# The weighted sum of the last tile's v rows: from TensorE to VectorE

### What does this kernel compute?

```python
def block(t):                                   # 128 tokens
    ...                                         # product-key search
    idx = jnp.take_along_axis(cidx, pos, axis=-1)
    g = jax.nn.softmax(top, axis=-1)
    a = jax.nn.gelu(jnp.einsum('tpkd,td->tpk', u[idx], t).astype(jnp.float32), approximate=False)
    return jnp.einsum('tpk,tpkd->td', (g * a).astype(t.dtype), v[idx])

x = x + gt2 * peer_ffn(modulate(rms_norm(x, norm2[l]), sh2, sc2), ...)
return rms_norm(x, norm_f)                      # then the second block: dense layers
```

### What was edited?

The v rows of tile 3 are gathered as the u rows are: gather j brings, for each of the 128 tokens, the row of its j-th expert (a gather of kind "w"). VectorE multiplies the first such row by its weight, and then scales each further row and adds the running sum, writing the result into the row's own ring slot; the slot of a row is free when the next one has been added. TensorE turns the last slot's row instead of `ytok`. The turned indices of tile 3, its placed weights and its eviction by ScalarE go. The tick positions of the rows stay.

```diff
-        for j in range(P):
-            yield "v", 3, j
+        for j in range(HK):
+            yield "w", 3, j
...
                 if was is not None:
                     kind, t, j = ORDER[was]
-                    pool.wait_ge(dot_done if kind == "u" else v_used, t * P + j + 1)
+                    if kind == "w":
+                        pool.wait_ge(v_used, t * P + j + 2)
+                    else:
+                        pool.wait_ge(dot_done if kind == "u" else v_used, t * P + j + 1)
...
+                elif kind == "w":
+                    pool.nop(nofuse=True)
+                    pool.indirect_dma_start(row(n), None, io["v"], bass.IndirectOffsetOnAxis(idx[:, t, j:j + 1], 0)).then_inc(land[GATHERS[n][0]], 16)
...
             def turn_sum(t, half):
                 bank = sum_bank(t, half)
-                pe.wait_ge(y_out, t + 1)
+                if t == 3:
+                    pe.wait_ge(v_used, t * P + HK)
+                else:
+                    pe.wait_ge(y_out, t + 1)
+                summed = row(TURN["w", 3, HK - 1]) if t == 3 else ytok
...
-                for t in (2, 3):
-                    for j in range(0, P, GROUPS):
-                        yield sum_at(t, j + GROUPS - 1)
-                        sum_rows(t, range(j, j + GROUPS))
+                for j in range(0, P, GROUPS):
+                    yield sum_at(2, j + GROUPS - 1)
+                    sum_rows(2, range(j, j + GROUPS))
...
-                for r in range(1, ROUNDS):
-                    if r >= 2:
-                        yield sum_at(3, (r - 1) * TOKENS - 1) + STEP
-                    place_weights(3, r)
-                    if r == 4:
-                        square(2)
-                yield SUMMED[1] + STEP
-                leave(3)
+                yield sum_at(3, SUM_AT[1] + TOKENS)
+                square(2)
...
+            def add_row(j):
+                n = TURN["w", 3, j]
+                if j == 0:
+                    dve.wait_ge(wgt_done, TT)
+                    dve.wait_ge(v_used, 3 * P)
+                landed_row(dve, n)
+                if j == 0:
+                    dve.tensor_scalar(row(n), row(n), wgt[:, 1, 0:1], None, ALU.mult).then_inc(v_used, 1)
+                else:
+                    dve.wait_ge(v_used, 3 * P + j)
+                    dve.scalar_tensor_tensor(row(n), row(n), wgt[:, 1, j:j + 1], row(TURN["w", 3, j - 1]), ALU.mult, ALU.add).then_inc(v_used, 1)
...
+                for j in range(HK):
+                    yield sum_at(3, j)
+                    add_row(j)
...
-                    token_indices(3)
```

More of the change, by code:

```diff
@@ L1499, in sum_at @@
     def sum_at(t, j):
-        return used_at("v", t, j) + (2 * STEP if t == 3 else 0)
+        return used_at("w", t, j) + 2 * STEP if t == 3 else used_at("v", t, j)
     SUMMED = [sum_at(t, P - 1) for t in range(2, TT)]
@@ L1511, in program @@
     MORE = [(RING + k, TURN["v", 0, 0], TURN["v", 1, P - 1] + 1) for k in range(4)] + [(RING + 4, 0, KEPT), (RING + 5, 0, KEPT)]
-    MORE += [(TOKEN_SLOTS[t], LENT_AT, TOKENS_AT if t else P) for t in reversed(range(TT))] + [(TOKEN_SLOTS[t], TURN["v", t, 16], len(ORDER)) for t in (2, 3)]
+    MORE += [(TOKEN_SLOTS[t], LENT_AT, TOKENS_AT if t else P) for t in reversed(range(TT))] + [(TOKEN_SLOTS[t], TURN["v" if t == 2 else "w", t, 16], len(ORDER)) for t in (2, 3)]
     row_spaces = ([ring[:, k, :] for k in range(RING)] + [within("hT", f"pe_more{k}", k * D, [P, D])[:, :] for k in range(4)]
@@ L1543, in used_before @@
         kinds = [kind for kind, _, _ in ORDER[:n]]
-        return kinds.count("u"), kinds.count("v")
+        return kinds.count("u"), kinds.count("v"), kinds.count("w")
     def rows_left(eng, n):
-        dotted, summed = used_before(n)
+        dotted, summed, added = used_before(n)
+        assert not added
         eng.wait_ge(dot_done, dotted)
@@ L1786, in _ @@
                 if p:
-                    sp.wait_ge(v_used, TT * P)
+                    sp.wait_ge(y_turned, 2 * TT)
                     sp.wait_ge(dot_done, TT * HK)
@@ L1965, in turn_sum @@
                     at = (half * (KC // 2) + k) * P
-                    mm = pe.transpose(ps[:, bank, k * P:(k + 1) * P], ytok[:, at:at + P], ident[:, :])
+                    mm = pe.transpose(ps[:, bank, k * P:(k + 1) * P], summed[:, at:at + P], ident[:, :])
                 mm.then_inc(y_turned, 1)
@@ L1971, in add_squares @@
                 if t == 1:
-                    pe.wait_ge(vidx_ready, TT)
-                if t % 2 == 0:
+                    pe.wait_ge(vidx_ready, TT - 1)
+                if t == 0:
                     pe.wait_ge(spot_ready, ROUNDS * (t + 1) + SQUARES_AT // TOKENS + 2)
@@ L1981, in sums_beside @@
                 turn_weights(2)
-                for t in (2, 3):
-                    for j in range(0, P, GROUPS):
-                        yield sum_at(t, j + GROUPS - 1)
-                        sum_rows(t, range(j, j + GROUPS))
+                for j in range(0, P, GROUPS):
+                    yield sum_at(2, j + GROUPS - 1)
+                    sum_rows(2, range(j, j + GROUPS))
             def turns_beside():
-                yield DOTTED[3] + 3 * STEP
-                turn_weights(3)
                 for half in range(2):
@@ L2334, in _ @@
                             add_squares(0)
-            turn_indices(3)
             turn_sum(1, 0)
@@ L2441, in square @@
                 act.wait_ge(y_added, 2 * t + 2)
+                if t == 3:
+                    act.wait_ge(y_summed, t)
                 act.activation(ytok.rearrange("p (k n) -> p k n", k=KC), xT[:, :, t * P:(t + 1) * P], ACT.Square).then_inc(y_squared, 1)
@@ L2453, in weights_beside @@
                     place_weights(2, r)
-                yield DOTTED[3] + 4 * STEP
-                place_weights(3, 0)
                 yield SUMMED[0] + STEP
                 leave(2)
-                for r in range(1, ROUNDS):
-                    if r >= 2:
-                        yield sum_at(3, (r - 1) * TOKENS - 1) + STEP
-                    place_weights(3, r)
-                    if r == 4:
-                        square(2)
-                yield SUMMED[1] + STEP
-                leave(3)
+                yield sum_at(3, SUM_AT[1] + TOKENS)
+                square(2)
                 yield SUMMED[1] + 4 * STEP
```

### What did one profiled run look like?

How to read it: one execution, slowest core, us unless ns; L and a number is a source line. 1 busy time by engine, 2 the same in 40 slices (tenths; PEclk the granted TensorE clock), 3 DMA queues, 4 the chain that set the end, 5 groups by cost and what they waited for, 6 DMA issues and landing times.

```text
span 2709.8 us, 43488 instructions
## 1 busy us (share of the span) xinstructions
PE 2291.6 (85%) x16384; PEld 1694.9 (63%) x16384; DVE 1895.8 (70%) x4182; ACT 903.6 (33%) x1614; POOL 1072.0 (40%) x1029
## 2 busy tenths in 40 slices
PE   7999999898554556665959889879999999999998
PEld 5787877556110111111738778635878999997998
DVE  3565886998766667767997777673444786677766
ACT  4555663211100000000124334333333554466544
POOL 0000000575677777776877656477552000000000
PEclk8999999998689888888969999869999999999999
DMA  7432114799999999999999999999997555562554
GB/s 299 167 144 81 49 69 178 291 408 408 409 409 410 409 409 409 409 409 400 363 386 403 408 408 408 410 373 405 408 405 286 167 179 180 187 209 86 185 189 148
DMA packets 225231, 810.32 MB, mean 299 GB/s; under 512 B 24704, under 2 KB 30720, under 8 KB 223232
## 3 DMA queue, kind: packets, MB, share of 16 engines
q0 software_dynamic: 147456, 536.94, 50.2%
q1 hardware_dynamic: 76992, 270.09, 27.9%
q10 hardware_dynamic: 576, 0.52, 0.1%
HBM read 805.35 MB, written 2.10 MB: 298 GB/s over the span
## 4 chain that ended last, share of the span: by engine, by line
PE 40%; DMA 26%; DVE 10%; issue 5%; POOL 3%; ACT 1%; POOLq 0%; DVEq 0%; SPq 0%; ACTq 0%
DMA pe_ring<-in_v,pe_vidx 13%; PE ps L2013 10%; PE ps L2014 9%; PE ps L2015 9%; DMA pe_ring<-in_u,pe_idx 6%; PE ps L1948 5%; DVE pe_ring L2856 5%; DMA pe_more<-in_v,pe_vidx 2%; POOL pe_ring L1841 2%; PE ps L2012 2%; DMA pe_more<-in_u,pe_idx 1%; PE ps L1903 1%; DMA pe_htok<-in_v,pe_vidx 1%; DMA la_v<-in_v,pe_vidx 1%; DMA la_k<-in_u,pe_idx 1%
## 5 line engine op out<-in xcount | busy, mean ns | idle before, releaser
L1948 PE MATMUL ps<-pe_ring,pe_spot 128*32 128x512 f32 x1588 | 393.3, 733 | 185.6 <-DMA pe_ring<-in_v,pe_vidx 171.1
L1835 POOL DMA_INDIRECT pe_ring<-in_u,pe_idx x409 | 440.7, 1078 | 216.0 <-issue 101.0
L1841 POOL DMA_INDIRECT pe_ring<-in_v,pe_vidx x397 | 410.7, 1035 | 183.7 <-issue 105.3
L2013 PE MATMUL ps<-la_h_hi,la_w_hi 128*128 128x256 f32 x1696 | 479.8, 283 | 3.5 <-DVE la_w_lo L2909 1.5
L2909 DVE TENSOR_TENSOR la_w_lo<-la_w_raw,la_w_hi 128x1024 fp32r<-128x1024 f32 (+1 forms) x348 | 415.4, 1194 | 96.2 <-ACT la_w_hi L2478 95.2
L2014 PE MATMUL ps<-la_h_lo,la_w_hi 128*128 128x256 f32 x1696 | 475.6, 280 | 0.0
L2015 PE MATMUL ps<-la_h_hi,la_w_lo 128*128 128x256 f32 x1696 | 475.6, 280 | 0.0
L2478 ACT ACTIVATE la_w_hi<-la_w_raw 128x1024 fp32r<-128x1024 f32 (+1 forms) x348 | 359.9, 1034 | 314.1 <-DMA la_w_raw<-in_down 98.3
L2856 DVE CUSTOM_DVE_ANT_0 pe_ring<-pe_ring,ps 128x1024 f32<-128x1024 f32 x237 | 285.6, 1217 | 128.9 <-DMA pe_ring<-in_u,pe_idx 126.1
L2013 PEld LDWEIGHTS ps<-la_h_hi,la_w_hi 128*128 128x128 f32 x1696 | 321.1, 189 | 33.3 <-issue 23.3
L1948 PEld LDWEIGHTS ps<-pe_ring,pe_spot 128*32 128x32 f32 x1588 | 77.4, 124 | 408.3 <-issue 240.3
(11 more groups left out here) (409 smaller groups left out, 3924.6 us busy)
## 6 DMA issues: line engine op xcount, KB each, us to landing
la_w_raw<-in_gate SPq DMA_DIRECT2D x88, 512.0 KB, 4.4
la_w_raw<-in_up SPq DMA_DIRECT2D x88, 512.0 KB, 4.2
la_w_raw<-in_down SPq DMA_DIRECT2D x64, 448.0 KB, 5.0
la_w_raw<-in_a_in SPq DMA_DIRECT2D x40, 512.0 KB, 5.5
wring<-in_w_in SPq DMA_DIRECT2D x32, 512.0 KB, 4.2
la_w_raw<-in_down SPq DMA_DIRECT2D x32, 512.0 KB, 4.2
wring<-in_wq SPq DMA_DIRECT2D x22, 512.0 KB, 7.2
xT<-in_w_mod_rows SPq DMA_DIRECT2D x8, 1024.0 KB, 4.9
```

The costliest lines, as they stand in the source:

```text
L1835: pool.indirect_dma_start(row(n), None, io["u"], bass.IndirectOffsetOnAxis(idx[:, t, j:j + 1], 0)).then_inc(land[GATHERS[n][0]], 16)
L1841: pool.indirect_dma_start(row(n), None, io["v"], bass.IndirectOffsetOnAxis(vidx[:, t % 2, at:at + 1], 0)).then_inc(land[GATHERS[n][0]], 16)
L1948: return pe.matmul(ps[PER * grp:PER * grp + PER, half, :], spot[:, j // TOKENS % 2, grp, lo:lo + PER], row(n)[:, half * 512:(half + 1) * 5 ...
L2013: pe.matmul(slot(n), parts_hi[:, n % SPLIT, i, :], hi[:, k, :], start=first, stop=False)
```

### How long did it take before?

| | before |
|---|---|
| time, median of 3 runs | 2877.27 us (2875.48 to 2887.54) |
| span of the profiled execution | 2709.8 us |
| TensorE busy | 2291.6 us, 85% |
| VectorE busy | 1895.8 us, 70% |
| ScalarE busy | 903.6 us, 33% |
| GpSimd busy (issues the gathers) | 1072.0 us, 40% |
| matmuls L1948 (sum of v rows) | 1588 records, 393.3 us busy |

### Faster or slower?

The edit cost 0.64% of the run time.

The changed kernel takes 2893.97 us, the median of 20 runs (2883.57 to 2909.79); the kernel before took 2877.44 us in 20 runs beside them (2864.93 to 2888.89). The ratio is 1.0064 with a 95% interval of 1.0048 to 1.008: slower by 0.64%, or by some 17 us between the medians.

A forecast was written before the change was run, and what follows sets the result against it. VectorE was taken to become the limit: 274 to 284 us of work against a 245 us stage, 29 to 39 us more, plus 5 to 20 us of waits, gave 2922 us, range 2893 to 2962 us.

The forecast's parts named there:

- TensorE set the pace before, and 61 us of it could be saved: Stage summing the last 128 rows: TensorE always busy from 1900 to 2000 us; removing some 512 matmul records saves about 61 us.
- VectorE becomes the limit, with 274 to 284 us of work: Same stage: 156 to 166 us of new passes plus VectorE's existing 118 us exceed the stage's 245 us.
- the 1.22 to 1.3 us that I took: Time of one added VectorE pass over 128x1024 f32, each waiting for the one before; 128 passes make 156 to 166 us.
- The added 5 to 20 us for VectorE's own waits: Same stage: VectorE's waits on ScalarE and TensorE, no longer all hidden, add 5 to 20 us to the sum's 29 to 39.
- the forecast growth of 34 to 59 us: Growth of the summing stage: 29 to 39 us of VectorE work over 245 us, plus 5 to 20 us of waits.
- Where the stage takes 245 us now: Base length of the stage summing the last 128 rows, between about 1840 and 2085 us of the profile.
- The stretch behind the last summed row: After about 2085 us, where the summing stage ends: the prediction has no term for it.
- The strongest way to the other side: Summing stage: VectorE's passes overlap or use neighbouring slack, half of 61 us gained, 2847 us; faster by over 0.5% had 0.08.

### Why the prediction missed the size

**The cause of the measured outcome.** The kernel is 0.64% slower (1.0048 to 1.008) because the 128 new passes fill VectorE: it is busy for 260.7 of the 270 us in which they run, and the low parts of the weights (each weight less its rounded high part) that TensorE needs come from the same queue, so TensorE waits for them for 49.4 us. With VectorE's passes cut to a quarter of their columns the kernel took 2849.22 us, 0.65% under the kernel before; with TensorE's summing matmuls put back on top of the full passes it took 2891.7 us, the same as the changed kernel within the intervals. The added VectorE time costs; the saved TensorE time gains nothing while VectorE is the limit. The slowdown is small because VectorE was idle for 153 of the 268.2 us of this stretch in a usual execution of the kernel before, and the passes are 128 x 1.28 = 164 us.

**TensorE set the pace before, and 61 us of it could be saved: right in the work, without worth here.** With the matmuls put back TensorE was busy for 52 us more while the passes ran (at a granted clock of 0.98, against 0.94 without them), and the time stayed.

**VectorE becomes the limit, with 274 to 284 us of work: right in kind, slightly high.** In the stretch that the forecast meant (from 12.5 us after the last dot product to the last summed row) VectorE was busy for 266.8 us, 151.6 us more than before. A pass takes 1.28 us, inside the 1.22 to 1.3 us that I took, but it overlaps with what follows it: the next instruction starts 1.20 us after the start of a pass, and 1.38 us after where it is the next add. The pass that makes a low part, from which I took the lower value, shows 1.22 us; the Trainium skill, in "VectorE: DVE Perf Modes", section "The TRN2 errata", gives (N+151)/0.96 ns for an add of two fp32 tensors, and that is 1224 ns for 1024 elements. The trace agrees for that pass (1221 ns), and the one with the added scale, 1283 ns, is 59 ns above the formula.

**The added 5 to 20 us for VectorE's own waits: the waits meant were nil, and other idle time stood in their place.** I expected waits that had been slack to show among the passes. While they ran VectorE waited for other engines for 0.7 us in 270 us: once it is the slowest, what it needs from ScalarE and TensorE has come by the time it gets there. But in the whole stretch of 290.5 us it was not busy for 23.7 us, of which 14 us lie ahead of the first pass. So 245 us and the forecast growth of 34 to 59 us gave 279 to 304 us for a stretch that took 290.5 us, with the work somewhat too high and the idle time above its range: two misses that offset each other, so this agreement is partly luck.

**"Where the stage takes 245 us now": this is the step that failed most.** That length came from one profiled execution, with a span of 2709.8 us, while the timed runs lay at 2875 to 2888 us. In a second trace of the same kernel, of 2862.7 us, the stretch took 268.2 us. So the sum was made against a base 23 us too short, and the stretch grew by 22.3 us and not by 45. TensorE was idle for 17.3 us in it, against 4.4 in the first trace, and its matmuls took 10.3 us longer, at a granted clock of 0.95 against 0.99. Just ahead of the steady part ScalarE stood still for 19.4 us, which the first trace lacks, and in the 20 us around it TensorE was idle for 8.2 us; what releases ScalarE stays open, and so does the rest of the 23 us. The 245 us were read from the trace; what the prediction left out was that this execution was 6% shorter than the timed ones.

**The stretch behind the last summed row: put at no change, and it was 8.6 us shorter.** From there to the start of the second half the kernel before took 46.7 us and the changed one 38.1 us, with TensorE full in both. So from the last dot product to the second half the growth was 13.7 us (327.4 to 341.1 us), of the 19.0 us between the two spans; against the first trace (304.0 us) it was 37 us.

**The range.** 2893.97 us lies at the lower end of 2893 to 2962 us, but the forecast move was 45 us and the measured one about 17 us, so the size was missed by more than half. That it lies in the range at all owes something to the range's low end, 16 us above the kernel before, where the sum gave 34 us at the least.

**The strongest way to the other side, a gain of half the 61 us: it did not happen, and there was less to gain than 61 us.** With each pass cut to a quarter of its columns the gain on the kernel before was 24 us (2873.3 to 2849.22), with the DMA engines full at 408 GB/s from 2100 to 2200 us and TensorE busy for only 45 to 47 of 50 us. An estimate from the second trace of the kernel before says the same: its stretch moved 359 GB/s x 268.2 us = 96 MB, which take 236 us at 408 GB/s, so at most 32 us were to be had there without fewer bytes.

### What carries over to other kernels?

Work taken from the limiting engine is worth only the room that the receiving engine has in the same stretch: here 153 us of idle VectorE time (268.2 - 115.2) stood against 128 x 1.28 = 164 us of passes. The first trace showed less room, some 129 us of 245. Where the receiving engine also feeds the first one through an in-order queue, as here, its overload comes straight back as idle time of the first. Passes that each wait for the one before should not stand next to each other: 63 of the 127 adds did, and each lost 0.18 us by it, 11 us by this estimate, which is about what the stage grew by; no run tried another order. And before a difference is summed, compare the span of the profiled execution with the timed runs: where they are 6% apart, the lengths of the stages are those of another execution, while the durations of VectorE's instructions still hold (a dot product has 1.22 us in both traces).

### What did the runs show of the hardware?

- Starts of dependent passes on VectorE over 128x1024 f32 are 1.38 us apart, and 1.20 us where the trace shows no wait before the next instruction, though each pass is listed with 1.28 us. I take the 0.18 us between them for the price of the wait; where the program puts another instruction between two adds, it doesn't show (63 pairs of the first kind, 64 of the second, in the changed kernel and again with the matmuls put back).
- One program has executions of quite different length on one core: 2709.8 us in one trace, 2862.7 us in another. Most of the difference, 121.5 us, lies before the first half of the dense layers (1289.8 against 1411.3 us). In windows of 200 us from 700 to 1300 us the first trace shows 409, 409 and 398 GB/s, the second 342, 368 and 363 GB/s, and the four traces of the other kernels 332 to 369 GB/s. Why is open. The Trainium skill, in "DMA: Bandwidth & Descriptors", section "Bandwidth", gives about 358 GB/s to each of two cores that stream from one HBM domain. No run here shows whether another core was at work; cut into slices of 15 us, the second trace still reaches 409 to 412 GB/s between its dips.
